# A hybrid encoder block on eight cores: the first block's second half in a written-out order, the first two head pairs' buffers in rooms of the mLSTM stage, and weight panels' lower parts in two pieces

## The edit

Four things are done. The first block's second half gets an order written instruction by instruction on ScalarE and VectorE, with its sums of squares and its spread of roots at other places on TensorE. The buffers of pairs 0 and 1 both lie in rooms that the mLSTM stage has done with (`x_room`, which is also the lower part of the even blocks' tiles, and `v_room`, the values), and the loads of both pairs stand in the in-projection's DMA queue, each behind a wait for its room. A panel's lower part is made in two instructions, and TensorE waits for each half. The constants' first 8 columns are loaded ahead of the rest. Some of the last stage's buffers lie in these rooms, too, and `h1` is loaded after pair 2's queries.

```diff
-TURN_AFTER = [(4, 5, 7)] + [(0, 1, 3, 5)] * (BLOCKS - 1)
+TURN_AFTER = [(5, 6, 7)] + [(0, 1, 3, 5)] * (BLOCKS - 1)
...
     def rest(self, pool, n):
             pool.wait_ge(self.upper, n + 1)
-            kt = self.panels[n][1]
-            self.nc.gpsimd.tensor_tensor(self.slot(1, n)[:, 0:kt, :], self.raw[:, n % RAW, 0:kt, :],
-                                         f32(self.slot(0, n)[:, 0:kt, :]), ALU.subtract).then_inc(self.split, 1)
+            half = self.panels[n][1] // 2
+            for ks in (slice(0, half), slice(half, 2 * half)):
+                self.nc.gpsimd.tensor_tensor(self.slot(1, n)[:, ks, :], self.raw[:, n % RAW, ks, :],
+                                             f32(self.slot(0, n)[:, ks, :]), ALU.subtract).then_inc(self.split, 1)
+
+    def wait_split(self, pe, n, k):
+
+        half = self.panels[n][1] // 2
+        if k in (0, half):
+            pe.wait_ge(self.split, 2 * n + 1 + k // half)
...
-            sp.dma_start(consts.all[:], columns).then_inc(constants_loaded, 16)
+            sp.dma_start(consts.all[:, 0:KD], columns[:, 0:KD]).then_inc(x_loaded[0], 16)
             for k in range(KD):
                 load_x(0, k)
                 load_w(k, M_WIDTH)
+                if k == 0:
+                    sp.dma_start(consts.all[:, KD:], columns[:, KD:]).then_inc(constants_loaded, 16)
...
+            sp.wait_ge(cols_turned, 1)
+            landed(sp, N_K)
+            pairs.load_keys(sp, 0)
+            sp.wait_ge(scored, H * TILES)
+            sp.wait_ge(Rq_done, H)
+            pairs.load_bias(sp, 0)
+            landed(sp, N_A)
+            pairs.load_queries(sp, 0)
             store(sp, N_V)
+            sp.wait_ge(num_done, H)
+            landed(sp, N_K + 1)
+            pairs.load_keys(sp, 1)
             store(sp, N_V + 1)
-
             sp.wait_ge(normed, H)
-            for m in (N_V, N_V + 1):
-                sp.wait_ge(stage_stored[m % 2], ((m - N_A) // 2 + 1) * 16)
-            pairs.load(sp, 0)
+            landed(sp, N_V)
+            pairs.load_values(sp, 0)
             store(sp, N_V + 2)
+            for n in range(OUT, OUT + 2):
+                ring.load(sp, n)
+            sp.wait_ge(ring.filled, FIRST_FILL[N_V + 3] + 1)
+            landed(sp, N_A + 1)
+            pairs.load_queries(sp, 1)
+            pairs.load_bias(sp, 1)
+            landed(sp, N_V + 1)
+            pairs.load_values(sp, 1)
             store(sp, N_V + 3)
-            for n in range(OUT, OUT + RAW):
+            for n in range(OUT + 2, OUT + RAW):
                 ring.load(sp, n)
...
+                    if k == KD:
+                        sum_squares(0)
...
+                spread_roots(0)
...
             def keys(b, h):
+                for k in range(KD):
+                    if h == 0:
+                        pe.wait_ge(x_split, KD * b + k + 1)
+                    if b == 1 and k == KD // 2:
+                        if h == 0:
+                            sum_squares(1)
+                        if h == 1:
+                            sum_ahead(0)
...
             def fill(n, i):
+                for k in range(KD):
+                    if i == 0:
+                        ring.wait_split(pe, n, k)
...
         def _(sp):
-            pairs.load(sp, 1)
             sp.dma_start(halo_bias[:], pairs.halo_bias).then_inc(halo_loaded, 16)
-            sp.dma_start(h1[:], xT[:, T - Q:T].rearrange("(k p) t -> p k t", p=P)).then_inc(h1_loaded, 16)
             for c in range(2, PAIRS):
                 sp.wait_ge(k_split, 2 * (c - 1))
                 pairs.load_keys(sp, c)
                 sp.wait_ge(q_split, c - 1)
                 pairs.load_queries(sp, c)
+                if c == 2:
+                    sp.dma_start(h1[:], xT[:, T - Q:T].rearrange("(k p) t -> p k t", p=P)).then_inc(h1_loaded, 16)
```

More of the change, by code:

```diff
@@ L205, in fill_at, with in_projection @@
     return FIRST_FILL[n] + i
-def in_projection(nc, ring, consts, mixed, pairs, early, early_hi, z_room, xT, columns, w_in, zA, ident, ones, eps):
+def in_projection(nc, ring, consts, mixed, pairs, early, early_hi, x_lo_room, v_room, z_room, xT, columns, w_in, zA, ident, ones, eps):
     H, W1 = M_HEADS, M_DIM + 1
@@ L581, in _ @@
             first_products()
-            sum_squares(0)
             for b in range(BLOCKS):
@@ L799, in _ @@
                         k_to_sbuf(b, TURN_AFTER[b].index(s))
-                    if s in ((0, 1) if b else (4, 5)):
-                        tap(n + 2 + s % 4)
-                    if s in ((2, 3) if b else (5, 7)):
-                        silu(n + s if b else n + s // 2)
-                    if b == 0 and 1 <= s <= 4:
-                        for k in (2 * s - 2, 2 * s - 1):
-                            round_x(1, k)
-                            squares(1, k)
-                    if 0 < b < BLOCKS - 1 and s < 4:
+                    if s < 2:
+                        tap(n + 2 + s)
+                    elif s < 4:
+                        silu(n + s)
+                    if b < BLOCKS - 1 and s < 4:
                         squares(b + 1, 2 * s)
@@ L1077, in _ @@
                 key_bank(0, h)
+            split_x(1, 0)
             other_taps(0)
             other_taps(1)
-            for b in range(BLOCKS):
+            for k in range(1, 4):
+                split_x(1, k)
+            other_taps(2)
+            split_x(1, 4)
+            other_taps(3)
+            for k in range(5, KD):
+                split_x(1, k)
+            gates_of(0)
+            add_eps(1)
+            put_roots(1)
+            for b in range(1, BLOCKS):
                 n = H * b
-                if b:
+                if b > 1:
@@ L1111, in _ @@
+                weigh_values(b - 1)
+                key_bank(b, 3)
+                if b + 1 < BLOCKS:
+                    split_x(b + 1, 6)
+                    split_x(b + 1, 7)
+                keep_state(b - 1)
                 other_taps(n + 2)
[L1112 to L1114 removed]
                 other_taps(n + 3)
[L1116 to L1118 removed]
                 if b + 1 < BLOCKS:
@@ L1217, in _ @@
             split_wv(KD - 1, 0)
+            split_wv(0, 1)
             inverse_root(0)
-            for k in range(KD):
+            for k in range(1, KD):
                 split_wv(k, 1)
@@ L1278, in __init__ @@
         self.k2, self.q_hi, self.q_lo = [], [], []
-        self.add(early, first_keys, early_hi)
+        for others, keys in zip(raw_rooms, key_rooms):
+            self.add_raw(others, keys)
+        self.add_parts(early_hi)
         self.k_rounded, self.k_split, self.q_rounded, self.q_split = pools.sems("k_rounded k_split q_rounded q_split")
@@ L1283, in __init__, with add_raw @@
             [pools.sem(f"{n}_loaded{s}") for s in range(2)] for n in ("k", "q", "v", "bias"))
-    def add(self, others, keys, parts):
+    def add_raw(self, others, keys):
         b, q, v = self.SIZES
@@ L1291, in add, with add_parts @@
         self.vT.append(others[:, b + q:b + q + v])
+    def add_parts(self, parts):
+        by_head = lambda columns: columns.rearrange("p (h t) -> p h t", h=2)
         self.k2.append(by_head(parts[:, 0:2 * A_SLOTS]))
@@ L1371, in attention @@
         a = Pools(nc, ctx, "att")
-        pairs.add(a.sb("second", [P, sum(pairs.SIZES)]), a.sb("second_keys", [P, 2 * A_SLOTS]),
-                  a.sb("second_parts", [P, pairs.PARTS], fp32r))
+        pairs.add_parts(a.sb("second_parts", [P, pairs.PARTS], fp32r))
         vT, bias, k2, HALOS = pairs.vT, pairs.bias, pairs.k2, pairs.HALOS
@@ L2055, in build_program @@
         z_room = base.sb("z_room", [P, M_HEADS * (PRE + BANK)])
-        pairs = Pairs(nc, base, zA, own_bias, halo_bias, early, z_room, early_hi)
-        in_projection(nc, ring, consts, mixed, pairs, early, early_hi, z_room, xT, columns, w_in, zA, ident, ones, eps)
+        with ExitStack() as first:
+            x_lo_room = Pools(nc, first, "all").sb("x_lo_room", [P, KD * BANK], fp32r)
+        x_room = base.sb("x_room", [P, KD * BANK])
+        v_room = base.sb("v_room", [P, TOK * M_HEADS * (M_DIM + 1)])
+        pairs = Pairs(nc, base, zA, own_bias, halo_bias, (early, x_room), (z_room, v_room), early_hi)
+        in_projection(nc, ring, consts, mixed, pairs, early, early_hi, x_lo_room, v_room, z_room, xT, columns, w_in, zA, ident, ones, eps)
         mix_hi = base.sb("mix_hi", [P, KD, Q], fp32r)
```

192 lines of the change are left out of this document (101 added, 91 removed).

## What the kernel has to compute

```python
a = rmsnorm(h, g_mix); z = a @ w_in
qk = silu(causal_dwconv(z[q,k columns], w_qk_conv, b_qk_conv))         # width 4
mh = head_layernorm(mlstm_chunkwise(mq, mk, mv, mi, mf)) * sigmoid(mo)  # 4 heads x 128
ah = chunk_band_attention(aq, ak, av, rel_bias)                         # 8 heads x 64, 576-key band
h = h + concat([mh, ah]) @ w_out
h = h + conv_glu_ffn(rmsnorm(h, g_ffn), ...)                            # 2816 wide, gelu gate
h = h + (p @ w_ple_proj) * sigmoid(rmsnorm(h, g_ple) @ w_ple_gate)
return rmsnorm(h, g_final)
```

## The kernel as it stood

| What | us |
|---|---|
| median of 3 runs (lowest, highest) | 730.52 (728.65, 733.16) |
| profiled execution, its own time | 730.81 |
| its span on the slowest core, core 4 | 729.1 |
| spans of the eight cores | 719.3 to 729.1 |
| PE busy / DVE / ACT / POOL in the span | 666.8 / 363.0 / 361.4 / 343.7 |

### Profiler output for the unedited kernel

One profiled execution on the slowest core, in us unless ns is written; L12 is line 12 of the kernel. 1 busy time (PEld: TensorE's weight loads), 2 busy tenths in 40 slices (PEclk: granted clock), 3 DMA queues, 4 the chain that ended last, 5 costly groups with the idle time before them and its releaser, 6 DMA issues. The chain is left out here.

```text
span 729.1 us, 11958 instructions; the slowest of 8 cores (719.3 to 729.1 us)
## 1 busy us (share of the span) xinstructions
PE 666.8 (91%) x4652; PEld 618.9 (85%) x4652; DVE 363.0 (50%) x743; ACT 361.4 (50%) x641; POOL 343.7 (47%) x205
## 2 busy tenths in 40 slices
PE   5984999999999869999998689899999999999995
PEld 4874889889889859788888678798999999999995
DVE  3553584184164273267624357376555565331374
ACT  5538446455425541224114556366666666454462
POOL 3645004104102355244221444185988788888772
PEclk9997899999999978999999899999999999999997
DMA  7731403700001344413157990274766667576451
GB/s 188 178 110 29 88 1 76 157 0 1 1 1 32 85 103 97 113 53 87 41 145 214 250 245 22 55 219 118 194 186 185 187 179 190 160 207 190 118 146 58
DMA packets 124144, 85.88 MB, mean 118 GB/s; under 512 B 3380, under 2 KB 115892, under 8 KB 123572
## 3 DMA queue, kind: packets, MB, share of 16 engines
q1 hardware_dynamic: 124088, 85.12, 45.1%
HBM read 80.12 MB, written 4.98 MB: 117 GB/s over the span
## 5 line engine op out<-in xcount | busy, mean ns | idle before, releaser
L155 POOL TENSOR_TENSOR w_lo<-w_raw,w_hi 128x1024 fp32r<-128x1024 f32 (+1 forms) x108 | 241.5, 2250 | 159.1 <-ACT w_hi L149 158.8
L149 ACT ACTIVATE w_hi<-w_raw 128x1024 fp32r<-128x1024 f32 (+1 forms) x108 | 106.4, 988 | 75.9 <-PE inp_pF L78 48.5
L76 PE MATMUL rest_pF<-rest_x_hi,w_hi 128*128 128x258 f32 (+1 forms) x416 | 119.1, 286 | 4.1 <-POOL w_lo L155 3.1
L78 PE MATMUL rest_pF<-rest_x_hi,w_lo 128*128 128x258 f32 (+1 forms) x416 | 117.5, 282 | 0.0
L77 PE MATMUL rest_pF<-rest_x_lo,w_hi 128*128 128x258 f32 (+1 forms) x416 | 117.4, 282 | 0.0
L1189 POOL TENSOR_TENSOR all_mixed<-all_mixed 128x512 f32<-128x512 f32 x28 | 40.2, 1437 | 106.5 <-ACT all_mixed L648 106.5
L76 PEld LDWEIGHTS rest_pF<-rest_x_hi,w_hi 128*128 128x128 f32 x416 | 78.6, 189 | 5.5 <-issue 3.9
L77 PEld LDWEIGHTS rest_pF<-rest_x_lo,w_hi 128*128 128x128 f32 x416 | 79.0, 190 | 0.1
L78 PEld LDWEIGHTS rest_pF<-rest_x_hi,w_lo 128*128 128x128 f32 x416 | 78.5, 189 | 0.0
L78 PE MATMUL inp_pF<-w_hi,inp_x_lo 128*128 128x260 f32 x232 | 67.0, 289 | 0.0
L77 PE MATMUL inp_pF<-inp_x_lo,w_hi 128*128 128x258 f32 (+2 forms) x192 | 64.5, 336 | 0.0
(11 more groups left out here) (316 smaller groups left out, 1738.8 us busy)
## 6 DMA issues: line engine op xcount, KB each, us to landing
w_raw<-w_ffn_up SPq DMA_DIRECT2D x44, 512.0 KB, 5.1
w_raw<-w_in SPq DMA_DIRECT2D x20, 512.0 KB, 5.3
all_early<-xT SPq DMA_DIRECT2D x32, 256.0 KB, 5.1
w_raw<-w_ffn_down SPq DMA_DIRECT2D x16, 512.0 KB, 4.5
w_raw<-w_out SPq DMA_DIRECT2D x8, 512.0 KB, 7.6
w_raw<-w_ple_gate SPq DMA_DIRECT2D x8, 512.0 KB, 3.7
zA<-inp_stage SPq DMA_DIRECT2D x8, 416.0 KB, 5.8
w_raw<-w_ffn_down SPq DMA_DIRECT2D x8, 384.0 KB, 3.9
```

The lines of the kernel that those rows point to most:

```text
L76: nc.tensor.matmul(out, w_hi(k), x_hi(k), start=start and k == 0, stop=False)
L78: last = nc.tensor.matmul(out, w_lo(k), x_hi(k), start=False, stop=stop and k == kt - 1)
L149: self.nc.scalar.activation(self.slot(0, n)[:, 0:kt, :], self.raw[:, n % RAW, 0:kt, :], ACT.Copy).then_inc(self.upper, 1)
L155: self.nc.gpsimd.tensor_tensor(self.slot(1, n)[:, 0:kt, :], self.raw[:, n % RAW, 0:kt, :], f32(self.slot(0, n)[:, 0:kt, :]), ALU.subtract) ...
```

## Timing with the edit

Run time went down by 3.5%.

The changed kernel took 704.49 and 705.44 us; the ratio to the kernel before is 0.9647, interval [0.9595, 0.9699]. The forecast was 700.5, range 694 to 710: the kernel is faster by 25.7 us, where the forecast said 30. The profiled execution took 704.49 with a span of 702.8 on core 6.

What follows compares the result with a forecast made beforehand. TensorE was taken as the bound, busy 666.8 of 729.1 us, with time to save where it waits. Savings of 16.8 + 11 + 1.5 + 0.6 = 29.9 us take 730.8 to 700.9, predicted as 700.5; range 694 to 710.

Steps and rivals of the forecast that it cites:

- Block 0: Second half of block 0, replayed in the new order: head 1 of block 1 begins at 71.2 instead of 88.40; 16.8 us taken.
- the start: Kernel start: moving 231 KB of constants behind the first tile's load saves 0.6 us, between 0 and 1.2.
- the end of the squares: Block 0's second half: 1.0 us added for ACT's waits; last square made at 64.5, its addition done at about 66.
- The 2.08 of a turn: Block 0: ACT and GpSimd alternate on the squares at 2.08 us a turn; seven turns take 14.6 us.
- third rival: Last stage: GpSimd becomes the bound, with 512-column pieces at 1.75 us, not 1.28; 755 us; chance 0.03.
- 0.8 + 2.8 + 1.0: Block 0's end: us for the sums, the other four key steps, and spread and turn, before PE begins head 1.
- first rival: Block 0: engines keep alternating and PE's clock drops again, so only 9 of 17 us come; 708 us; chance 0.15.
- Attention: Pairs 0 and 1 loaded early, so ACT stops waiting for them: 7 plus 3.9 us, 11 saved, bounds 7 to 12.
- the 3.9 for pair 1: Attention: pair 1 falls from 17.08 us to pair 2's 13.19, as pair 2's queries load earlier.
- SP's queue: In-projection's DMA queue: stores behind the early pair loads make nothing wait, 0 us; up to 5 lost if it jams.
- second rival: Value panels: stores behind the bias hold VectorE's buffers (+5) and pair 1 lands late (4 of 11 lost); 709.5 us; chance 0.11.
- Pieces: Last stage: lower parts in two pieces remove two PE waits, about 1 us each, less 0.5 in the last sixteen panels; 1.5 saved.

Runs made afterwards that it cites:

- e10: Changed kernel with TensorE summing block 1's last square itself, two key steps later, and head 3's turn ahead of the roots' spread: 699.8 to 702.9 us (five runs; a sixth 709.9).
- e3: Changed kernel with the loads of pairs 0 and 1 and of h1 back at their old places in SP's queue: 713.10 us, attention 67.72 for 59.03.
- e8: Changed kernel with only pair 1 loaded late, at the start of the attention: 712.32 us, attention 66.69 for 59.03.
- e2: Changed kernel with each panel's lower part in one instruction again: 704.50 and 706.63 us, last stage 259.67 for 256.89.
- e12: Changed kernel with 896 unused bytes ahead of the two tiles of gated activations: 705.76 us, last stage 260.34 for 256.89.
- e4: Changed kernel with the tiles of gated activations 16,384 bytes lower, their earlier place: 715.10 to 718.91 us in four runs, two to six cores at clock 0.93 or 0.94.
- e1: Changed kernel with block 0 in the earlier kernel's order on all four engines: 713.57 and 714.04 us, head 1 of block 1 at 87.14.
- e6: Changed kernel with most last-stage panels' lower parts in four pieces instead of two: 726.12 us (cores 6 and 7 at clock 0.93 and 0.94), last stage 266.5.

## Afterwards

### Why the prediction was right, and where its terms were off

*Block 0 (forecast 16.8 and 0.6 for the start, measured 13.2).* The mechanism of the replay was right: the spread at 42.01 for 42.0, and 0.22 left of the waits for value copies. PE's first four steps of the next keys ended at 66.01 where the prediction has 64.5, which cost nothing, since the squares came later still. Two terms were too small.

The first is the end of the squares. "Its addition is done at about 66": it was 68.42 on core 6. Between the copy of the roots and its last square ACT waited 3.3 us (1.24, 0.64 and 0.31 for additions, 0.55 for PE, 0.53 for VectorE), where the prediction adds 1.0, and the last two additions took 1.69 and 1.73. The 2.08 of a turn was read where VectorE stood idle; in the new order VectorE makes taps and lower parts beside these additions. The 1.75 of such a case stood in the earlier trace rows, and the prediction used it for its third rival only. The second is the clock: "0.8 + 2.8 + 1.0" from the sums to head 1 is at full clock; it was 75.05 - 68.52 = 6.5 for 4.6. Together 2.0 (the sums at 68.5 for 66.5) + 1.9 = 3.9, which is 75.05 - 71.2. e10 wins 2.9 of them back.

The bound of 9 that the first rival named, a ping-pong kept up by the low clock, did not come: from 55 to 66 us the granted clock is 1.00. The start's 0.6 is 0.2 to 0.4 on the mean of the cores and was not there on core 6, whose first rounding began at 6.91.

*Attention (forecast 11, measured 10.0 on the profiled cores, 8.6 on the mean).* The mechanism stands (e3, e8), with one attribution to mend: it is pair 1's early queries that free pair 0. Two sizes were off. The profiled core 4 was one of three whose pair 1 took 17 us; on the other five it took 13.2 to 14.4, so the 3.9 for pair 1 was that core's, not the kernel's. And the granted clock still falls in one pair on every core: either in pair 0 (0.83 or 0.84, 10.2 to 10.5 us for 9.73; cores 3, 4, 5 and 7) or in pair 3 (0.85 to 0.88, 23.2 to 23.8 us for 21.9; cores 0, 1, 2 and 6). The forecast had no term for that.

*SP's queue (forecast 0).* Right: the stretch from head 1 to the attention is as long as before, and VectorE's waits from 340 to 395 us are for PE, ACT and the barrier, none for a store. The second rival falls.

*Pieces (forecast 1.5, measured 2.8 by e2).* Right in kind. The 0.5 charged to the last sixteen panels was a gain: PE's waits there went from 1.31 to 0.22 us.

*The step that was missing (1.5 of the last stage's 4.3).* The forecast took the rooms for a matter of loads. They also moved the tiles of gated activations, and with that the down panels run in the faster rhythm, 2.3 us less. (The 2.8 of the pieces and these 2.3 are 0.8 more than the stage's 4.3: with whole panels, in e2, the last sixteen panels take 44.8 us, 0.9 more than before the change, by the second wait there, which the kernel before does not have.) e12 brings the slower rhythm back by putting 896 bytes ahead of these tiles, e4 on cores 0 to 3. The rows of the kernel before show the slower rhythm only as the duration of the matmul, so the forecast had nothing to take this term from. That it made up for part of what block 0 fell short was luck.

Still open: by which rule an address tips the rhythm, what decides it where the clock rises within the panels, and part of the 1.5 us that e1 regains.

### What to carry to other kernels

Where engines wait for each other in turn, replay the stretch in the new order with durations from the trace, and end the replay with the chain's slowest turn, read where the other engines are as busy as they will be, and with what PE's clock does behind the wait that is left; work that PE has at hand belongs into that wait. Size a contention term from all the cores' timelines, not from the slowest core that the page shows. And when a change moves tiles in memory, compare the durations of the matmuls that read them before giving their stage's gain to the edit that was meant to bring it.

### What the runs showed of the hardware that was not expected

TensorE runs one and the same stream of 256-column matmuls with a weight load each in one of two steady rhythms: 61.8 us / 525 starts = 117.7 ns, or 59.5 / 525 = 113.3 ns (176 x 3 matmuls, first to last). Without a wait, one of them holds for the whole of the stretch. On every core that entered the stretch at full clock it went with the operands' address (16,384 bytes up: faster; 896 more: slower). Where the clock rose within the stretch, either came: in e4, entered at 0.81 with the slower one's address, the faster on cores 4 to 7 and the slower on cores 0 and 1; in e6, with the faster one's address, the slower on three of eight cores behind a wait of 2.45 us.

The step between rows (1032 or 1088 bytes) made no difference to a matmul of 258 columns: 282 to 283 ns either way.
